# Expert-weight casts as one transfer each, a one-hot product with swapped operands, and a preload placed behind the eighth store

### What is the reference?

```python
def _moe_swiglu(h, router_w, wg, wu, wd):
    # top-2-of-8 routed SwiGLU experts; softmax over the two selected logits
    b, s, d = h.shape
    t = h.reshape(b * s, d)
    logits = (t @ router_w).astype(jnp.float32)
    top_v, top_i = lax.top_k(logits, TOP_K)
    w = jax.nn.softmax(top_v, axis=-1)
    gates = jnp.einsum('nk,nke->ne', w, jax.nn.one_hot(top_i, N_EXPERTS, dtype=jnp.float32)).astype(h.dtype)
    out = jnp.zeros_like(t)
    for e in range(N_EXPERTS):
        out = out + gates[:, e:e + 1] * _swiglu(t, wg[e], wu[e], wd[e])
    return out.reshape(b, s, d)
```

### What does the change do?

Three things change. `cast` issues a whole chunk as one transfer, with rows of 48 KB read and 24 KB written, wherever its counter stands at a chunk's start; `cast_part` still issues thirds between the adaLN loads. The product for tile 0 takes the one-hots as the weights and streams 512 columns of `hrow`, so it yields untransposed rows; ScalarE copies them to a new tile `row0`, and 8 transposes by the identity give what `hp` gave before. The first preload moves from ahead of the first store to the place ahead of the ninth (`tt_ == 8`).

```diff
     for half in range(2):
+        for t_ in range(16):
+            x = mm(ps[:, 4 + half, :], K.oh0[:, t_, :], K.hrow[:, t_, half * 512:(half + 1) * 512], t_ == 0, t_ == 15)
+        x.then_inc(*S["pe_step"].tick("r0", half))
+    for half in range(2):
+        pe.wait_ge(S["act_step"], "r0c", half)
         for q in range(4):
             dc = half * 4 + q
-            for t_ in range(16):
-                x = mm(ps[:, 4 + half, q * 128:(q + 1) * 128], K.hrow[:, t_, dc * 128:(dc + 1) * 128], K.oh0[:, t_, :], t_ == 0, t_ == 15)
+            x = mm(ps[:, 4 + half, q * 128:(q + 1) * 128], K.row0[:, dc * 128:(dc + 1) * 128], identb, True, True)
         x.then_inc(*S["pe_step"].tick("hp", 0, half))
...
+    for half in range(2):
+        ac.wait_ge(S["pe_step"], "r0", half)
+        copy(K.row0[:, half * 512:(half + 1) * 512], ps[:, 4 + half, :]).then_inc(*S["act_step"].tick("r0c", half))
     prep_h(0)
...
     def cast(n):
-        cast_part(3 * n)
+
+        for _ in range(n):
+            q = K.ncast // 3
+            if q < NE * NCH and K.ncast % 3 == 0:
+                K.ncast += 3
+                e, c = q // NCH, q % NCH
+                r0 = (e * 5 + c) * 128 if c < 5 else e * 128
+                dst, src = (K.wsc_d, K.mw_d) if c < 5 else (K.wsl_d, K.ml_d)
+                p.dma_start(out=dst[r0:r0 + 128, :], in_=src[r0:r0 + 128, :]).then_inc(*S["cast%d" % (e > 0)].tick(q, 2, by=16))
+            else:
+                cast_part(3)
...
     d(out=K.iota[:, :], in_=K.iota_d).then_inc(*S["rconst"].tick(1, by=16))
-    preload(0)
     for tt_ in range(16):
+        if tt_ == 8:
+            preload(0)
         if tt_ == 12:
             sp.wait_ge(S["opa"], 1, 31)
             preload(1)
...
     K.oh0 = at(F + 82432, "oh0", [128, 16, TS], BF16)
+    K.row0 = at(81408, "row0", [128, D], BF16)
```

### Where does the old version spend its time?

One profiled execution on the slowest core, in us unless ns is written; L12 is line 12 of the kernel. 1 busy time (PEld: TensorE's weight loads), 2 busy tenths in 40 slices (PEclk: granted clock), 3 DMA queues, 4 the chain that ended last, 5 costly groups with the idle time before them and its releaser, 6 DMA issues.

```text
span 3223.6 us, 72885 instructions; the slowest of 8 cores (3166.7 to 3223.6 us)
## 1 busy us (share of the span) xinstructions
PE 2817.3 (87%) x29031; PEld 1934.7 (60%) x29389; DVE 1244.7 (39%) x2490; ACT 1245.2 (39%) x1782; POOL 484.6 (15%) x540
## 2 busy tenths in 40 slices
PE   4887888889999998868888674999999998999998
PEld 2454555444455553435555464878778887787787
DVE  1568655156334446667552241212222221221122
ACT  2556889973111114557999540111111111111111
POOL 0001000010000000010000034222222222222221
PEclk8999989999999999989999966999999999999999
DMA  9878999999899879979999976162671456715311
GB/s 204 135 128 98 114 111 110 115 121 129 129 148 156 123 115 114 110 117 116 111 110 110 140 197 220 31 239 42 229 243 25 116 174 220 239 30 169 97 32 21
DMA packets 139210, 418.12 MB, mean 130 GB/s; under 512 B 46400, under 2 KB 83008, under 8 KB 115136
## 3 DMA queue, kind: packets, MB, share of 16 engines
q0 software_dynamic: 96272, 343.86, 65.8%
q1 hardware_dynamic: 39152, 67.90, 6.9%
q10 hardware_dynamic: 3456, 1.68, 0.2%
HBM read 1090.05 MB, written 187.20 MB: 396 GB/s over the span
## 4 chain that ended last, share of the span: by engine, by line
PE 62%; ACT 13%; DMA 10%; issue 8%; DVE 5%; SPq 0%; ACTq 0%; another core or an unknown queue 0%; DVEq 0%; POOL 0%; POOLq 0%
PE psall L370 61%; ACT pt L1015 10%; DMA wb_s<-wsc,wix 5%; DMA out<-xrow 2%; DMA xin<-x 1%; DVE xT L1423 1%; DMA wb_s<-wsl,wil 1%; DMA xp<-yd 1%; DMA mixd<-og 1%; ACT L1015 0%; ACT og L1015 0%; SPq L2243 0%; PE psall L907 0%; ACTq L201 0%
## 5 line engine op out<-in xcount | busy, mean ns | idle before, releaser
L370 PE MATMUL psall<-hTt,wb_s 128*128 128x128 bf16 x13728 | 822.9, 221 | 46.1 <-DMA wb_s<-wsc,wix 44.9
L370 PEld LDWEIGHTS psall<-hTt,wb_s 128*128 128x128 bf16 x13728 | 801.6, 99 | 96.7 <-issue 55.6
L1015 ACT ACTIVATE pt<-psall,rk 128x1024 bf16<-128x1024 f32 (+1 forms) x592 | 602.0, 1096 | 49.4 <-PE psall L370 47.1
L1415 DVE TENSOR_TENSOR aT<-sg,psall 128x512 bf16<-128x512 f32 x234 | 150.5, 643 | 910.2 <-PE psall L370 906.7
L1015 ACT ACTIVATE sg<-psall 128x512 f32<-128x512 f32 x234 | 131.4, 562 | 921.6 <-PE psall L370 912.1
L370 PE MATMUL psall<-qp,kp 96*128 96x512 bf16 x1168 | 355.2, 384 | 83.4 <-ACT pt L1015 73.0
L370 PE MATMUL psall<-wb_s,aT 128*128 128x512 bf16 x1484 | 364.5, 379 | 12.2
L2188 POOL DMA_INDIRECT wb_s<-wsc,wix x190 | 190.1, 1000 | 765.1 <-PE psall L370 717.8
L370 PEld LDWEIGHTS psall<-va,pt 128*128 128x128 bf16 x4640 | 211.8, 99 | 111.7 <-issue 29.6
L1423 DVE SCALAR_TENSOR_TENSOR xT<-psall,mod,xT 128x512 f32<-128x512 f32 x320 | 234.7, 748 | 51.9 <-PE psall L370 35.8
L370 PE MATMUL psall<-va,pt 128*128 128x65 bf16 x4640 | 235.4, 195 | 20.5 <-issue 18.2
(11 more groups left out here) (285 smaller groups left out, 3008.7 us busy)
## 6 DMA issues: line engine op xcount, KB each, us to landing
wsc<-moe_w POOLq DMA_DIRECT2D x120, 1024.0 KB, 44.9
wb_s<-wsc SPq DMA_DIRECT2D x5, 3072.0 KB, 13.6
wsl<-moe_wl POOLq DMA_DIRECT2D x24, 512.0 KB, 42.9
adab<-ada_w POOLq DMA_DIRECT2D x8, 1536.0 KB, 14.8
hs<-zt SPq DMA_DIRECT2D x13, 780.0 KB, 20.8
hld_s<-hs SPq DMA_DIRECT2D x39, 260.0 KB
adab<-ada_w POOLq DMA_DIRECT2D x8, 1024.0 KB, 11.1
out<-xrow SPq DMA_DIRECT2D x16, 512.0 KB, 8.0
```

The source lines that it names most:

```text
L370: return nc.tensor.matmul(o, lhsT=w, rhs=x, start=start, stop=stop)
L1015: return nc.scalar.activation(out=o, in_=x, func=f, scale=scale, bias=bias)
L1415: return v.tensor_tensor(out=o, in0=a, in1=b, op=op)
```

### What were the times without the change?

| what | value |
|---|---|
| time, median of 3 runs | 3249.78 us (3207.69 to 3368.91) |
| time of the profiled execution | 3224.83 us |
| its span, slowest core; all cores | 3223.6 us; 3166.7 to 3223.6 us |
| TensorE busy, granted clock (core 0) | 2817.3 us (87%), 0.953 |
| last cast issued | 1753.9 us |
| casts, issue to landing, min/median/max | 14.8 / 44.6 / 127.3 us |
| stores out<-xrow, issue to landing, min/median/max | 2.6 / 8.0 / 44.5 us, first issued at 1821.3 us |
| first preload, issued | 1809.5 us |
| preloads of 3 MB, issue to landing, min/median/max | 13.4 / 13.6 / 36.1 us |
| matmul 128x512 of the down projection, mean | 379 ns |

### What happened to the run time?

Run time went up by 1.6%.

The changed kernel took 3256.72 us (median of 4 runs, 3254.48 to 3260.9) against 3228.74 us for the kernel before. The ratio, which leaves disturbed runs out and so is not the quotient of the two medians, is 1.0157, 95% interval 1.0132 to 1.0181. The change made the kernel slower, by 1.6%.

What follows compares the result with a forecast made beforehand. Two stretches before the expert tiles were taken to matter: router stores and the one-hot product. Terms 22 - 5 + 15 + 5 - 5 = 32 us off some 3225 gave 3195 us, range 3150 to 3245.

Steps and rivals of the forecast that it cites:

- longer cast packets priced at 5 us, with 5 us gained for a faster drain: Merged casts: backlog drains sooner, 5 us off; longer packets delay small loads (x, conv, mixer columns), some 5 us back.
- A packet of 24 KB: Merged casts: each packet was taken as 24 KB, 3.2 us at the same rate, making small transfers wait longer.
- The strongest way to the other side: First 1800 us: tripled turns hold small transfers; store 0's 20 us become 40, earlier stages lose 40 more: 3255 us.
- Stores behind a later preload: 22 off, 5 back: Router's row stores: without the first preload ahead, 22 of 42.6 us go; moved behind store 8, it costs 5 back.
- The one-hot product: 15 off: Before the experts: 32 wide matmuls and 8 transposes replace 128 matmuls; 15 off 47 us, though crawling may move on.
- instruction delivery starved by full engines: One-hot product: the last 39 matmuls crawled until 1988, a few instructions every 2.5 us, with no operand missing.

### Why was the prediction wrong?

The forecast was a gain of 32 us (3195 us, rounded from 3225 - 32 = 3193; range 3150 to 3245); measured were 3256.72 us, 1.57% slower. The main cause is the length of the cast packets. Merging each chunk's three casts into one transfer of contiguous rows turned packets of 8 KB into packets of 32 KB that hold a DMA engine for 4.7 us instead of 1.17 us, and TensorE's instructions, which come in blocks of 16 KB (pages) over a DMA queue through the same engines, waited behind them in the attention of both layers. With the casts put back into thirds, and all else of the change kept, the kernel took 3182.44 us (0.9951 of before); with the casts still merged but walked in runs of 8 KB it took 3181.53 us (0.9929); with the merged casts alone it took 3255.66 us (1.0181).

- **The step that failed: longer cast packets priced at 5 us, with 5 us gained for a faster drain.** The prediction charged them only to small data transfers (loads of x, convolution and mixer columns), and thought of slow instruction delivery only for the one-hot product behind the router, not for the mixers. Measured, the merged casts cost a factor of 1.021, about 66 us, and gained no rate (111 GB/s either way); the last cast landed at 1893 us instead of 1876, not sooner. Seen in the pieces, the two attention matmul groups account for 94 us more before the router (slowest core of each kernel): 48 us of further idle time in the probability-times-value product (20.5 to 68.7 us, nearly all "issue", time in which TensorE waited for nothing that the profile shows), and 29.5 and 17 us of longer busy time, at a granted clock of 0.91 instead of 0.97 (1500 to 1700 us, core 5). The waits for data that the prediction had named did not grow: the chain's waits for the convolution's and the mixer's columns were 7.7 to 9.8 us each before and 8.3 to 9.5 us after, and from the end of layer 0's attention to the start of layer 1's, which holds such loads too, nothing was lost (the shift against the kernel before was 38 us at both ends). One new wait of the chain, 13 us for an adaLN load, came at 176 us, before the first merged cast at 273 us.
- **Why TensorE's pages are the link.** This much is read from the trace and not from a run that changed the pages themselves: in layer 1's attention (1480 to 1800 us) of the changed kernel, 14 gaps of TensorE over 0.7 us that are put down to issue add up to 44 us on core 5, and each of them ends 0.8 to 1.6 us behind the landing of a 16 KB packet on the instruction queue, though such packets land only every 14 us or so. The same holds for all 118 such gaps of the eight cores. With the casts in thirds there are 9 of them on core 5, 10 us in all, and they too end 0.5 to 1.4 us behind such a landing. The Trainium skill, "Runtime: NRT & Kernel Launch", section "Instruction fetch mechanics", says that an engine's instructions are refilled in 16 KiB blocks of 256 over a DMA queue; the trace agrees (240 packets, 3.93 MB on queue 8). It also calls the cost of crossing a block mostly hidden; here, beside saturated engines, the measurement differs, with single gaps up to 5.9 us.
- **A packet of 24 KB.** The prediction took the row length, 24 KB, for the packet length. Rows of a whole chunk follow each other in memory, and the records show 32,768 bytes a packet. The 1.07 us that it worked out for a packet of 8 KB counted tiny packets in; the records give 1.17.
- **The strongest way to the other side was named, but under-weighted.** It said that turns of three times the length would cost the first 1800 us and give 3255 us; measured 3256.72. That the totals agree is luck: it put 20 us of the loss into the stores of the router stage, which got shorter, and 40 before it, where 93 us were lost. It had a chance of 0.05 for over 2% slower and lay above the upper edge of the range, because it was priced as waits of small data transfers, of which the chain showed few. The row to scale was TensorE's waits on issue before the first router row: 24 to 29 us a core beside 8 KB packets, which became 81 to 105 us beside packets four times as long, and 16 to 25 us with runs of 4 KB.
- **Stores behind a later preload: 22 off, 5 back.** From the router's first row to its last it took 97 us before and 66 us after, a gain of 30, but all of that is there without the moved preload, because the casts had ended before the router began: with the merged casts alone, and the preload where it was, it took 66 us as well. With the casts in thirds and the preload moved it took 82 us, so the move is worth about 14 us there (10 us with the casts in runs of 8 or 4 KB, 86 and 87 us). That mechanism was right, and the size somewhat below the net 17 forecast; beside the merged casts it was worth nothing.
- **The one-hot product: 15 off.** The prediction priced this from core 0, where the product took 47 us because its last 39 matmuls crawled, a few every 2.5 us. In that same execution it took 28 to 50 us on cores 0 to 3 and 9 to 10 us on cores 4 to 7, where there was nothing to gain; with the merged casts alone, which keep the old product, it was cores 4 to 7 that crawled (32 to 49 us against 9 to 10). In the changed kernel it ran in 8 to 10 us on every core. But on cores 2 to 7 the crawl only moved behind it, as the prediction had feared: on core 5, matmuls of the next broadcast and the first expert tile came mostly in ones and twos, 2 to 5 us apart, until about 2045 us, while the last scatter issue was at 2037. The second tile needs that scatter. With the casts in thirds the move of the preload and the one-hot part together gained 16 us, and the router's rows explain 14 of them; so little or nothing is left for the one-hot part. It was not run by itself.
- **What makes it crawl stays open.** The prediction took it for instruction delivery starved by full engines. Cast packets are not it: in the kernel before the last cast had landed by 1881 us on every core, some 60 us before the product began. Nor are full engines alone. From 1948 to 1980 us, with the scatter under way (core 0, then core 4; us; busy us and count of PE, PEld, DVE, ACT, POOL; granted clock, DMA share, GB/s):

```profile
1948.00:1980.00 32.00, 5.64 (x35) 2.77 (x34) 0.00 (x0) 0.60 (x1) 24.39 (x26) 0.57 1.01 369
...
1948.00:1980.00 32.00, 30.48 (x404) 25.20 (x404) 7.50 (x24) 5.84 (x9) 24.48 (x25) 1.00 0.98 361
```

  The engines were as full on core 4, and it got through 404 matmuls where core 0 got through 35. Unlike the gaps in attention, the steps of the crawl on core 0 end at no landing of a 16 KB packet; none landed from 1952 to 1988 us.

The crawl in the changed kernel, core 5, behind the one-hot product (TensorE's rows alone):

```profile
1998.86 9.08 PE L370 MATMUL psall<-hrow,oh 128*128 128x512 bf16 x32 [8.69 <-DVE oh L1422]
...
2028.01 0.77 PE L370 MATMUL psall<-dgs,rc 128*128 128x128 f32 x2 [4.34 <-issue]
2033.11 0.77 PE L370 MATMUL psall<-dgs,rc 128*128 128x128 f32 x2 [4.33 <-issue]
2033.66 3.19 PE L370 MATMUL psall<-hTt,wb_s 128*128 128x128 bf16 x28
...
2039.12 0.22 PE L370 MATMUL psall<-hTt,wb_s 128*128 128x128 bf16 x1 [2.27 <-issue]
2041.32 0.26 PE L370 MATMUL psall<-hTt,wb_s 128*128 128x128 bf16 x1 [1.98 <-issue]
2044.22 0.27 PE L370 MATMUL psall<-hTt,wb_s 128*128 128x128 bf16 x1 [2.63 <-issue]
```

The matmuls that remained crawled in the place of those that had been removed.

### What carries over to other kernels?

A background transfer that fills the DMA engines is better cut into short packets: ask not only what it costs per byte, but how long one of its packets holds an engine, because TensorE's instructions pass through the same engines. Here 8 KB packets instead of 32 KB ones were worth 2%, at the same rate; 4 KB ones showed no further gain. Look at TensorE's gaps put down to "issue" in a stage of many small matmuls; when they exist beside full engines, a longer packet multiplies them (from 24 to 29 us a core to 81 to 105 here), and the clock's fall behind the longer gaps comes on top. Removing instructions from a stretch in which they crawl may gain little if what follows crawls too and waits for the same transfer. And read such a stretch on several cores before pricing it: the one-hot product took 47 us on the slowest core and 9 to 10 us on four others of the same execution.

### What did the runs show that was not expected?

- Contiguous rows of 24 KB written by a casting transfer were joined into packets of 32,768 bytes (4.7 us each); runs of 8 and 4 KB that do not touch stayed as they were. The rate was 111 GB/s for 32 and 4 KB, 112 for 8 KB in one transfer.
- The Trainium skill, "DMA: Bandwidth & Descriptors", section "Queues, rings and completion order", says that an engine switches between queues only at a packet's end. The runs agree in direction: at the same rate and share, TensorE's waits on issue up to the first router row were 81 to 105 us a core with 32 KB, 22 to 28 us with 8 KB and 16 to 25 us with 4 KB, all three with one transfer a chunk.
- Part of the loss hid itself: the slower mixer gave the casts time to finish before the router, whose rows then took 66 us instead of 97.
